# ScalarE's expert loop turned by five chunks, with a gather of unsplit rows and moved weight splits

**Trace summary.** One profiled execution on the slowest core, in us unless ns is written; L12 is line 12 of the kernel. 1 busy time (PEld: TensorE's weight loads), 2 busy tenths in 40 slices (PEclk: granted clock), 3 DMA queues, 4 the chain that ended last, 5 costly groups with the idle time before them and its releaser, 6 DMA issues.

```text
span 1768.0 us, 23520 instructions
## 1 busy us (share of the span) xinstructions
PE 1739.9 (98%) x8957; PEld 1464.0 (83%) x8957; DVE 1400.4 (79%) x1303; ACT 1072.5 (61%) x921; POOL 66.8 (4%) x88
## 2 busy tenths in 40 slices
PE   8999999999999999999999999999999999999997
PEld 8998778888889988778888888888888888888775
DVE  7677767576667777678888988888898888888897
ACT  5543544444445436447677776777777776776774
POOL 2000000200000000001600000000000000000100
PEclk9999999999999999999999999999999999999999
DMA  7544446955555445468999999999999999999994
GB/s 238 176 149 161 159 152 210 362 184 189 190 163 172 154 156 167 165 217 317 398 391 383 383 370 372 390 377 374 377 380 379 379 378 384 373 375 379 395 389 154
DMA packets 246807, 506.58 MB, mean 287 GB/s; under 512 B 11344, under 2 KB 64720, under 8 KB 246736
## 3 DMA queue, kind: packets, MB, share of 16 engines
q1 hardware_dynamic: 241200, 486.14, 76.7%
q0 software_dynamic: 4352, 15.74, 2.4%
q10 hardware_dynamic: 1184, 3.73, 0.5%
HBM read 489.85 MB, written 15.73 MB: 286 GB/s over the span
## 4 chain that ended last, share of the span: by engine, by line
PE 86%; DVE 4%; ACT 4%; DMA 3%; issue 2%; ACTq 0%; DVEq 0%; SPq 0%
PE ps L1072 25%; PE ps L1074 25%; PE ps L1073 24%; PE ps L1079 4%; PE ps L1084 2%; PE ps L1080 2%; ACT w_hi L783 2%; ACT w_hi_new L783 2%; DVE w_lo L1565 1%; PE ps L1445 1%; DMA raw<-in_ffn_w_gate_dram 1%; DMA raw<-in_moe_w_up_dram 1%; DMA raw<-in_moe_w_gate_dram 1%; DVE w_lo L1560 1%; PE ps L1100 1%
## 5 line engine op out<-in xcount | busy, mean ns | idle before, releaser
L783 ACT ACTIVATE w_hi<-raw 128x2048 fp32r<-128x2048 f32 x316 | 589.3, 1897 | 102.4 <-PE ps L1074 70.3
L1565 DVE TENSOR_TENSOR w_lo<-raw,w_hi 128x2048 fp32r<-128x2048 f32 x192 | 432.8, 2286 | 60.5 <-ACT w_hi L783 60.4
L1560 DVE TENSOR_TENSOR w_lo<-raw,w_hi 128x2048 fp32r<-128x2048 f32 x121 | 276.6, 2291 | 121.0 <-ACT w_hi L783 120.3
L1073 PE MATMUL ps<-w_lo,xe_hi 128*128 128x512 f32 x640 | 249.1, 389 | 0.0
L1565 DVE TENSOR_TENSOR w_lo_new<-raw_new,w_hi_new 128x2048 fp32r<-128x2048 f32 x96 | 217.0, 2286 | 23.8 <-ACT w_hi_new L783 23.7
L1072 PE MATMUL ps<-w_hi,xe_hi 128*128 128x512 f32 x480 | 190.8, 398 | 2.5 <-DVE w_lo L1565 2.5
L1074 PE MATMUL ps<-w_hi,xe_lo 128*128 128x512 f32 x480 | 187.3, 390 | 0.0
L783 ACT ACTIVATE w_hi_new<-raw_new 128x2048 fp32r<-128x2048 f32 x96 | 179.8, 1913 | 2.0 <-DMA raw_new<-in_moe_w_up_dram 1.5
L1072 PE MATMUL ps<-w_hi_new,xe_hi 128*128 128x512 f32 x416 | 164.5, 396 | 0.9 <-DVE xe_lo L2019 0.9
L1074 PE MATMUL ps<-w_hi_new,xe_lo 128*128 128x512 f32 x416 | 162.2, 390 | 0.0
L783 ACT ACTIVATE silu_g<-ps 128x512 f32<-128x512 f32 x56 | 33.4, 597 | 199.2 <-PE ps L1074 199.2
(11 more groups left out here) (359 smaller groups left out, 3237.7 us busy)
## 6 DMA issues: line engine op xcount, KB each, us to landing
raw<-in_moe_w_up_dram SPq DMA_DIRECT2D x96, 1024.0 KB, 6.1
raw<-in_moe_w_down_dram SPq DMA_DIRECT2D x80, 1024.0 KB, 6.3
raw<-in_moe_w_gate_dram SPq DMA_DIRECT2D x64, 1024.0 KB, 6.2
raw<-in_w_in_dram SPq DMA_DIRECT2D x62, 1024.0 KB, 5.1
raw_new<-in_moe_w_gate_dram SPq DMA_DIRECT2D x48, 1024.0 KB, 6.3
raw_new<-in_moe_w_down_dram SPq DMA_DIRECT2D x32, 1024.0 KB, 6.9
raw_new<-in_moe_w_up_dram SPq DMA_DIRECT2D x16, 1024.0 KB, 7.0
raw<-in_ffn_w_gate_dram SPq DMA_DIRECT2D x11, 1024.0 KB, 5.3
```

The lines of the kernel that those rows point to most:

```text
L783: return eng.activation(dst, src, func, **kw)
L1073: eng.matmul(dst, a[0], b[1], start=False, stop=False)
L1560: tt(lo[c % RAW][:, 0:kt * n_], raw[c % RAW][:, 0:kt * n_], hi[c % HI][:, 0:kt * n_].bitcast(f32), ALU.subtract).then_inc(lo_done, 1)
L1565: tt(lo_moe[m % MRAW][:, :], raw_moe[m % MRAW][:, :], hi_moe[m % MHI][:, :].bitcast(f32), ALU.subtract)\
```

**Old kernel.**

| | before |
|---|---|
| median of 3 runs | 1769.24 us |
| the profiled execution's own time | 1769.99 us |
| its span | 1768.0 us |
| TensorE matmul busy | 1739.9 us (98%) |
| VectorE busy | 1400.4 us (79%) |
| ScalarE busy | 1072.5 us (61%) |
| DMA | 506.58 MB, mean 287 GB/s; 377 to 382 GB/s from 943 to 1660 us |
| chain of waits, by engine | PE 86%, DVE 4%, ACT 4%, DMA 3%, issue 2% |

**Computes.**

```python
u = _rmsnorm(x, norm_ffn[layer])                 # layer 1
probs = jax.nn.softmax(ut @ w_router)            # 8 experts
top_p, top_i = lax.top_k(probs, 2)
h = jax.nn.silu(jnp.einsum('td,edf->tef', xb, wg)) * jnp.einsum('td,edf->tef', xb, wu)
y = jnp.einsum('tef,efd->td', h * gb[..., None], wd)
x = x + y                                        # then a last rmsnorm
```

**Change tried.**

1. ScalarE's loop over the first seven experts is turned by five chunks: it does chunks 5 to 41 of expert e, chunks 0 to 4 of expert e+1, and then copies out and stores the result of e. The first five chunks stand ahead of the loop, the last expert's others behind it. The load of the overflow flag into a register moves behind the loop on ScalarE, TensorE and VectorE.
2. The first gather takes `x_gained`, scaled in place, as plain float32; its high and low parts are made from the gathered result. The separate high and low copies of the rows are gone.
3. The split in the first branch product comes behind the fourth product's read and not the second's; the split of layer 1's first memory chunk moves behind the transposes on ScalarE; one Newton round moves behind the low parts of the router's transposed input; four warming products at the start go; a small load of GpSimd moves down; the four fetches of result rows wait for chunks 0, 3, 6 and 9 of the last expert.

```diff
+    AHEAD_OF_RESULT = 5
...
-            eng.dma_start(mln[:, :], mlstm_norm[0].partition_broadcast(P)).then_inc(mln_loaded, 16)
...
             eng.wait_ge(masks_made, 1)
+            eng.dma_start(mln[:, :], mlstm_norm[0].partition_broadcast(P)).then_inc(mln_loaded, 16)
...
             for i in range(2 * TT):
+                eng.wait_ge(chunk_used, NDC + (E - 1) * EC + 3 * i + 1)
                 eng.indirect_dma_start(ycomb[:, i, :], None, moe_out, bass.IndirectOffsetOnAxis(crow[:, i:i + 1], 0))\
...
-                        act(xnhi[t][:, :], xg[:, t, :], scale=rstd[:, t:t + 1]).then_inc(xn_hi, 1)
+                        act(xg[:, t, :], xg[:, t, :], scale=rstd[:, t:t + 1]).then_inc(rows_ready, 1)
...
-                if "c" in a:
+                if "c" in a and not a.get("late"):
                     for m in split_now(a["c"]):
                         split_hi(m)
...
                     xt(a)
+                    if "then_split" in a:
+                        for m in split_now(a["then_split"]):
+                            split_hi(m)
...
+            def result_out(e):
+                eng.wait_ge(chunk_used, e * EC + (NDC + EC))
+                eng.wait_ge(y_stored, e * 16 + 16)
+                act(yrow[:, :], ps[:, 6:8, :].rearrange("p a b -> p (a b)")).then_inc(y_rows, 1)
+                eng.wait_ge(y_rows, e + 1)
+                dst = moe_out.rearrange("(e s) d -> e s d", s=P)[bass.ds(e, 1), :, :]
+                eng.dma_start(dst.rearrange("e s d -> (e s) d"), yrow[:, :]).then_inc(y_stored, 16)
...
+                    expert_part(0, 0, range(AHEAD_OF_RESULT), True)
+                    with eng.Fori(0, E - 1) as e:
+                        act(warm[:, :], ident[:, 0:1], ACT.Silu)
+                        expert_part(0, e, range(AHEAD_OF_RESULT, EC), True)
+                        expert_part(0, e + 1, range(AHEAD_OF_RESULT), True)
+                        result_out(e)
                     eng.wait_ge(flag_ready, 1)
                     overflow.append(eng.value_load(flag[0:1, 0:1], min_val=0, max_val=1))
-
-                    act(warm[:, :], ident[:, 0:1]).then_inc(y_stored, 16)
-                    eng.wait_ge(y_stored, 16)
-
-                    eng.wait_ge(xn_lo, TT)
-                    for t in range(TT):
-                        act(xg[:, t, :], xg[:, t, :], scale=rstd[:, t:t + 1]).then_inc(rows_ready, 1)
-                with eng.Fori(0, E - 1) as e:
-                    expert(r, e, True)
-                expert(r, E - 1, False)
+                    expert_part(0, E - 1, range(AHEAD_OF_RESULT, EC), False)
+                result_alone(r, E - 1)
...
-            keep_warm(8, 2)
+            keep_warm(4, 2)
...
-                for n_, parts_ in ((1, xnhi), (0, [xnlo[:, t, :] for t in range(TT)])):
-                    for t in range(TT):
-                        eng.wait_ge(xn_hi if n_ else xn_lo, t + 1)
-                        for k in range(KT):
-
-                            last = eng.matmul(ps[:, 2 * n_ + k // 4, (k % 4) * P:(k % 4 + 1) * P], parts_[t][:, k * P:(k + 1) * P],
-                                              pick[:, t, :], start=(t, k % 4) == (0, 0), stop=(t, k % 4) == (TT - 1, 3))
-                            if t == TT - 1 and k % 4 == 3:
-                                last.then_inc(m_gath if n_ else first_lo, 1)
+                eng.wait_ge(rows_ready, TT)
+                for b in range(2):
+                    for k in range(4):
+                        for t in range(TT):
+                            last = eng.matmul(ps[:, 2 + b, k * P:(k + 1) * P], xg[:, t, (4 * b + k) * P:(4 * b + k + 1) * P],
+                                              pick[:, t, :].bitcast(f32), start=t == 0, stop=t == TT - 1)
+                    last.then_inc(m_gath, 1)
...
-                rsqrt(rstd[:, :], var[:, :], nt[:, :], nti[:, :], (0,))
+                rsqrt(rstd[:, :], var[:, :], nt[:, :], nti[:, :], first=True, rounds=())
...
-                rsqrt(rstd[:, :], var[:, :], nt[:, :], nti[:, :], range(1, 2))
+                rsqrt(rstd[:, :], var[:, :], nt[:, :], nti[:, :], first=False, rounds=range(2))
...
-                            if a["pos"] == 0 and i == 0 and t == TT - 1:
+                            if a["pos"] == 0 and i == 1 and t == TT - 1:
                                 split_lo(a["c"] + AHEAD)
...
-                        eng.wait_ge(first_lo, b + 1)
-                        eng.tensor_copy(xelo[:, 4 * b:4 * b + 4, :].rearrange("p k s -> p (k s)"), ps[:, b, :]).then_inc(m_xelo, 1)
+                        eng.wait_ge(m_xehi, b + 1)
+                        part = [v[:, 4 * b:4 * b + 4, :].rearrange("p k s -> p (k s)") for v in (xelo, xehi)]
+                        tt(part[0], ps[:, 2 + b, :], part[1].bitcast(f32), ALU.subtract).then_inc(m_xelo, 1)
```

More of the change, by code:

```diff
@@ L314, in hybrid_trunk @@
         gain_f = at("gain_final", [P, D], off=f0 + 24576)
-        xnhi = [at(f"x_normed_hi{t}", [P, D], f32r, off=f0 + 16384 + t * D * 4) for t in range(TT)]
-        xnlo = at("x_normed_lo", [P, TT, D], f32r, off=f0)
         dmask = at("dil_mask", [P, DG, 3 * P])
@@ L449, in hybrid_trunk @@
         squares, m_squares = sem("mean_squares"), sem("moe_mean_squares")
-        xn_hi, xn_lo = sem("x_normed_hi"), sem("x_normed_lo")
         narrow_T, two_ready = sem("narrow_transposed"), sem("narrow_products_ready")
@@ L458, in hybrid_trunk @@
         zero_made, m_comb, m_tab = sem("zero_rows_made"), sem("moe_combined"), sem("moe_tables")
-        route_tot, first_lo = sem("route_totals"), sem("moe_first_low_parts")
+        route_tot = sem("route_totals")
         m_yhi = sem("moe_y_hi")
@@ L997, in gathered_hi, with expert_part @@
                     .then_inc(m_xehi, 2)
-            def expert(r, e, more):
-                act(warm[:, :], ident[:, 0:1], ACT.Silu)
+            def expert_part(r, e, ks, more):
                 alone = r or not more
-                for k, (kind, j, part) in enumerate(moe_chunks):
+                for k in ks:
+                    kind, j, part = moe_chunks[k]
                     if kind == "g" and part == 1:
@@ L1018, in expert, with result_alone @@
                         split_hi_moe(r, e, k + MAHEAD)
[L1019 to L1035, removed]
+            def result_alone(r, e):
+                eng.wait_ge(y_stored, 16 * E)
+                for h in range(2):
+                    if h:
+                        eng.wait_ge(chunk_used, e * EC + (NDC + (r * E + 1) * EC))
+                    else:
+                        eng.wait_ge(y_half, own(r, e))
+                    act(yhi[:, h * HC:(h + 1) * HC], ps[:, 6 + h, :]).then_inc(m_yhi, 1)
+            def result_out(e):
[5 more added lines that the diff above has]
+                eng.dma_start(dst.rearrange("e s d -> (e s) d"), yrow[:, :]).then_inc(y_stored, 16)
             def experts(r):
@@ L1044, in experts @@
                 if not r:
+                    act(warm[:, :], ident[:, 0:1], ACT.Silu).then_inc(y_stored, 16)
+                    eng.wait_ge(y_stored, 16)
+                if r:
+                    with eng.Fori(0, E - 1) as e:
+                        act(warm[:, :], ident[:, 0:1], ACT.Silu)
+                        expert_part(r, e, range(EC), True)
+                        result_alone(r, e)
+                    expert_part(r, E - 1, range(EC), False)
+                else:
+                    expert_part(0, 0, range(AHEAD_OF_RESULT), True)
+                    with eng.Fori(0, E - 1) as e:
+                        act(warm[:, :], ident[:, 0:1], ACT.Silu)
+                        expert_part(0, e, range(AHEAD_OF_RESULT, EC), True)
+                        expert_part(0, e + 1, range(AHEAD_OF_RESULT), True)
+                        result_out(e)
                     eng.wait_ge(flag_ready, 1)
                     overflow.append(eng.value_load(flag[0:1, 0:1], min_val=0, max_val=1))
-                    act(warm[:, :], ident[:, 0:1]).then_inc(y_stored, 16)
-                    eng.wait_ge(y_stored, 16)
-                    eng.wait_ge(xn_lo, TT)
-                    for t in range(TT):
-                        act(xg[:, t, :], xg[:, t, :], scale=rstd[:, t:t + 1]).then_inc(rows_ready, 1)
-                with eng.Fori(0, E - 1) as e:
-                    expert(r, e, True)
-                expert(r, E - 1, False)
+                    expert_part(0, E - 1, range(AHEAD_OF_RESULT, EC), False)
+                result_alone(r, E - 1)
                 for i in range(4):
@@ L1453, in experts_all @@
                     first_gather()
-                    eng.wait_ge(flag_ready, 1)
-                    overflow.append(eng.value_load(flag[0:1, 0:1], min_val=0, max_val=1))
                 with eng.Fori(0, E - 1) as e:
@@ L1458, in experts_all @@
                 expert(r, E - 1, False)
+                if not r:
+                    eng.wait_ge(flag_ready, 1)
+                    overflow.append(eng.value_load(flag[0:1, 0:1], min_val=0, max_val=1))
             def expert(r, e, more):
```

(12 more changed lines are left out.)

**Effect.**

| | before | changed |
|---|---|---|
| median, runs side by side | 1768.92 us | 1760.68 us (1760.13 to 1761.53, 5 runs) |
| the profiled execution's own time | 1769.99 us | 1761.53 us |
| its span | 1768.0 us | 1759.8 us |

A forecast was written before the change was run, and what follows sets the result against it. TensorE was taken as the bound, its matmuls busy for 98% of the span, so only idle time could be won: 2.0 + 1.0 + 0.4 + 1.6 + 0.3 - 0.7 = 4.6 us, hence 1764.6 us, range 1761.8 to 1768.6.

The forecast's parts named there:

- the first term: At an expert's end, ScalarE's 3.4 us of copy, store, loop turn and table reload fit 3.18 idle us: 2.0 of 2.9 won.
- gather, low parts under its second half: In the gather, the first half is split while the second runs: about 1.0 of 1.30 us of low-part casts goes.
- router, moved Newton round: At the router, its chain ends about 0.4 us earlier with the Newton round moved.
- split in the first branch product, both layers: TensorE's 2.3 us wait for `merged` in two layers, behind a 2.29 us split moved later; some returns, so 1.6 gained.
- split behind the transposes: The split moved behind the transposes gives perhaps 0.3 us.
- overflow flag loaded behind the loop: Behind the expert loop, nothing covers the flag's load on TensorE; from ScalarE's 0.83 us in the trace, a loss of 0.7.

**Why the prediction was too small, and its main step wrong.**

The kernel took 1760.7 us; 1764.6 us was predicted, with 1761.8 as the lower end.

**The main cause of the outcome is a table load that left the loop over experts, and not the moved copy of the result.** In the kernel before, the small operation ahead of ScalarE's loop is a Copy, so the loop is entered without Silu's table, and a load of 1.28 us stands inside it and runs in every turn: 14 loads in the trace, 8 in the changed kernel. Between two experts the load made the next expert's fourth split late, and TensorE stopped there in the second to the seventh expert. The change writes that operation as a Silu. Of this pair the diff above has the old line only:

```diff
-                    act(warm[:, :], ident[:, 0:1]).then_inc(y_stored, 16)
+                    act(warm[:, :], ident[:, 0:1], ACT.Silu).then_inc(y_stored, 16)
```

Put alone into the kernel before, that one word gave 3.5 us (1768.9 to 1765.4 us), and the six stops were gone. With the word, the copy may stand at the expert's end or behind the next expert's fifth chunk: 1760.6 and 1760.7 us. Taken out of the changed kernel with the copy at the expert's end, together with the waits of the fetches of result rows, it cost 3.4 us (1760.6 to 1764.0 us), and the six stops were back.

The turned loop takes the load out too, even without the word: with the turn alone put into the kernel before there were 8 loads, since the Silus of the first five chunks then stand ahead of the loop, and it gave 2.6 us. So in the changed kernel the load is gone for two reasons, each of which suffices. What moving the copy would do while the load stays was not measured.

**The step that failed** was the first term: "turned by five chunks, the same work falls into the 3.18 us for which ScalarE is idle", worth 2.0 us. This stretch gave 4.7 us, and without those 2.7 us more the time would have been some 1763.4 us, inside the range. The work was not the same. I had counted the reload of the table into the 3.4 us that had to be moved, and did not ask why it was there or whether it would stay. Without it, copy, store and turn are 2.1 us, and they delay nothing at the expert's end. The turn is not free of risk either: with the copy behind the second chunk in place of the fifth, the same 2.1 us made the time 6.7 us longer (1767.4 us).

The Trainium skill, page "ScalarE: Activation LUTs", section "What ACT_TABLE_LOAD costs", gives 1283 ns for the load, and 1380 ns more for a drain with each switch. The load agrees, 1283 ns in every kernel here. The second part isn't paid in this loop: from the end of the copy to `warm` there are 2.23 us with the load and 0.95 us without it, and the difference is 1.28 us.

**Its size was off too.** I took the row of the waits, 2.9 us in nine stops for low parts, as all there was to win. The seven stops that went show 2.5 us in the rows (0.24 to 0.38 us at the fourth chunk of six experts, 0.83 at the eleventh of the last), and the stretch became 4.7 us shorter. A matmul of 512 columns is recorded as 0.39 us and follows the last after 0.23 us in a full stream, so the first 0.16 us of a stop lie under the record of the matmul before it, and the first matmul behind the stop takes 0.1 us more. A stop shown as 0.25 us cost 0.5 to 0.6.

This is what the Trainium skill says on the page "TensorE: Matmul & The Clock Gate", in "Step-by-step: what each phase is for": in a stream the drain of one matmul lies under the fill of the next, and a lone one can't hide it. The trace agrees, with a record of 0.39 us at a distance of 0.23.

**The other terms**, predicted and read from the two traces:

| term | predicted | measured |
|---|---|---|
| turned loop (in truth the table load, six borders) | -2.0 | -3.6 |
| last expert's stop | in the 2.0 | -1.1 |
| gather, low parts under its second half | -1.0 | -1.05 |
| router, moved Newton round | -0.4 | -0.6 |
| split in the first branch product, both layers | -1.6 | -1.2 |
| split behind the transposes | -0.3 | -1.2 |
| overflow flag loaded behind the loop | +0.7 | 0 |
| start | none | +0.5 |

The gather, whose first half is now split while its second half runs, held in size and mechanism. The split moved inside the first branch product gave less than the 1.6 us: of a wait of 1.15 us in each layer, 0.64 us came back some 5 us later, as a wait for `gates`. That some would return was foretold, but not over half. The split moved behind the transposes took away a whole wait of 0.93 us and its hidden part, which I had cut to a third for no reason. The load of the overflow flag left no gap on TensorE behind the loop; I had taken its price from ScalarE, which was waiting at the time. The router's 0.6 us are read from the two traces only; no run put that Newton round back alone.

**The start was not in the sum.** The changed kernel has four warming products fewer, and in its trace TensorE's granted clock came back later. Views by windows, of 13 to 17 us, before and changed (us, busy of each engine, granted clock, DMA share, GB/s):

```profile
13.00:15.00 2.00, 2.00 (x19) 2.00 (x18) 1.85 (x1) 1.31 (x5) 0.00 (x0) 0.93 1.05 401
15.00:17.00 2.00, 1.69 (x15) 1.52 (x14) 2.00 (x6) 2.00 (x6) 0.00 (x0) 1.00 1.02 391
```

```profile
13.00:15.00 2.00, 2.00 (x12) 2.00 (x11) 2.00 (x2) 1.97 (x6) 0.00 (x0) 0.50 1.04 409
15.00:17.00 2.00, 2.00 (x11) 2.00 (x11) 2.00 (x6) 2.00 (x3) 0.00 (x0) 0.50 1.03 387
```

At 0.50, which is 1.2 GHz, the 16 transposes of `mem` took 3.68 us, and 2.17 before. But of the three other kernels with four warming products two show full clock from 15 us on and first weight products at 15.8 and 15.9 us, and one is as late as this one, at 16.9; here it is 16.7, and 16.4 in the kernel before. The four kernels with eight warming products were all back at full clock by 14 us, but had their first weight product at 15.7 to 16.4 us. So the 0.5 us need not be there in another execution, and no mean cost of the four products is shown.

**What stays open** is the last expert, 1.1 us of the 8.2. In the kernel before, TensorE stops at its eleventh chunk for 0.83 us:

```profile
1662.40 0.50 PE L1072 MATMUL ps<-w_hi,xe_hi 128*128 128x512 f32 x1 [0.83 <-DVE w_lo L1565]
```

With the one word it was 0.41 us, and with the changed kernel's copy put back at the expert's end it was not seen. With the turn alone in the kernel before, and in the changed kernel with both splits and the warming products put back, it was gone too, but the stop of 0.2 us at the sixteenth chunk was 1.2 and 1.3 us. In the four kernels with such a stop it comes 21.1 to 21.5 us after GpSimd's first fetch of result rows. The turn delays the last store of results, and so this fetch, from 7.5 to 22 us behind the last expert's start, and the stop stands later by as much. Shortly before the stop ScalarE waits for a weight transfer, 1.63 us in the kernel before and 2.35 us in the two with the later stop. But the other kernels fetch the rows too and have no such stop, and with the fetches' waits taken away none came. What decides it was not found.

**What to carry to other kernels.**

When a small stall of a helper engine delays the engine that bounds, ask what the stall is made of before moving it: here 1.28 of 3.4 us were a table load that one word ahead of the loop removed, and the moved copy added nothing to that. Look for loads that repeat with the turns of a loop, and enter the loop with the table that its body needs. And price a stop of a matmul stream by the distance of starts around it, not by its idle row.

**What the runs showed of the hardware that was not expected.**

- A stop of the matmul stream costs about 0.3 us more than its wait shows: 0.16 us that the record of the last matmul covers, and 0.1 us on the first one behind it. With some 0.25 us shown, that is the larger part.
- TensorE is idle from about 7 to 9.3 us. In five of the eight kernels its granted clock then fell to 0.50 by 11 us at the latest, and came back anywhere from 13 to between 17 and 18 us. In three kernels that are alike up to there, the first weight product stood at 15.79, 16.72 and 16.90 us.
- In the other three kernels the granted clock shows 1.00 throughout. One of them kept full pace, 16 products of the start in 1.96 us. The other two took 3.35 and 3.50 us for 16, as at 0.50: there the row of the clock did not show what the matmuls did.
- A plain float32 product of 128x128 by a 0/1 matrix took 3.84 us for 16 (32 recorded, 0.12 us each), about the same as the 32 products of rounded high and low parts before (3.79 us from 794.58).
